# A fused transformer block on eight cores: unread TensorE products left at the start only, heads' norm and residual rewritten, the order of all steps and loads placed anew

## The chip, the cores and the metric

The kernel runs on the 8 cores of one Trainium2 chip. Every core computes the output of its own 128 tokens; nothing is exchanged. The metric is the device time in microseconds of the slowest core. A profile is one execution, and its rows are those of the core that was slowest in it, core 4, unless another core is named. "Strip" below is one unit of 1024x256 weights of the adaptive modulation.

## What is computed

```python
h = modulate(rmsnorm(x, g_pre_mix), sh1, sc1)            # latent tokens; hc: context tokens
q, k, v, gq, gk, gv, gg, zf, zb = split_columns(h @ w_in)
attn = window_attention(rope(q), rope(k), v, k_ctx, v_ctx, sink)
o = gla_chunked(...) + flip(gla_chunked(flip ...))        # gated linear attention, both directions
gla = rmsnorm(o, g_gla_norm) * silu(gg)                   # per head of 64: the heads' norm
y = concatenate([attn, gla]) @ w_out                      # "wo"
x = x + gt1 * rmsnorm(y, g_post_mix)                      # the residual
f = swiglu(modulate(rmsnorm(x, g_pre_ffn), sh2, sc2), w_ffn_in, w_ffn_out)
out = x + gt2 * rmsnorm(f, g_post_ffn)
```

One layer, 1024 latent and 256 context tokens, model width 1024, all in float32. `sh1, sc1, gt1, sh2, sc2, gt2` come from `silu(c) @ w_ada + b_ada`, 24 strips.

## The kernel before

**Tiling.** A core holds ten slots of 128 tokens: its own block, the block ahead, the block behind, two of context, and five far blocks of which it needs only the keys and values of the linear attention. Products are split in three (high x high, low x high, high x low parts), so every weight unit is first split: ScalarE writes the high part (`split`, L1649), VectorE the low one (`split low`, L1888), two halves each.

**Order of work.** Nothing is scheduled at run time. Each engine runs through a list of steps and waits on semaphores. TensorE's list is `STEPS`: all steps sorted by a place from the table `WHEN`. The lists of VectorE, ScalarE and GpSimd (`steps_of`) add an offset for the engine and the kind of step, and one for the single step from the table `MOVED`; the entries of `MOVED` for TensorE ("PE") are read by nothing. SyncE issues the loads in the order of the list `LOADS`, ScalarE those of the later strips (`ada load`).

**The front.** Strips 0 to 7 (`ada`, L1208) give shift and scale of the first norm. Their places are four, so strip u+4 is loaded once strip u is used. `ada turn` (L1250) brings each strip's row into columns, `mod` (VectorE, L1863) makes shift and scale of all eight. Between them TensorE stacks the gates' weights (`gates stack`, L1345), whose parts VectorE then makes (L1948 to L1952), and sums squares of three slots (`stat`, L1259). `h` (L1876) is the modulated input, `proj` q0 (L1277) the first projection, kv (L1287) the next.

**Unread products.** `keep warm` multiplies into a bank that nobody reads. It stands at four places, with the counts of this table:

```python
KEEP_WARM = {"start": 15, "first norm": 6, "mixed": 14, "second norm": 6}
```

"first norm" stands between strip 7 and its turn, "mixed" between the last product of `wo` and the turn of h, "second norm" between the turn of h and the feed-forward. Each is two records of 128x256 in the trace (L1201).

**Heads' norm.** `gla out` g (0 and 1, four heads each): ScalarE squares the result of `inter` g (L1461, L1765), VectorE sums by head (L2127), ScalarE makes the root (L1623, L1625), VectorE multiplies by it (L2130) and by the gate (L2134), then TensorE turns the part of the mix (L1473) for `wo` (L1490). The last far state, `S_dir` (L2111), is spread over the heads (L2119) for `inter` 1.

**Residual and second norm.** `post mix`: ScalarE squares both halves of y (L1778) and makes the root, VectorE adds to x (L2153), ScalarE squares the new x (L1782) and makes its root, VectorE makes a diagonal matrix of it (L2155), and TensorE turns x and scales it by one product with that matrix (`h2 turn`, L1502). VectorE and ScalarE modulate (L2162, L1795) and split (L1790, L2167), and the feed-forward begins (L1516, L1543).

Of the kernel before, what the change touches and what calls it, by code (L numbers as in the profile page):

```python
# [22 lines left out]
ALU = mybir.AluOpType  # L23
# [7 lines left out]
P = 128  # L31
# [139 lines left out]
class InOrder:  # L171
# [14 lines left out]
KEEP_WARM = {"start": 15, "first norm": 6, "mixed": 14, "second norm": 6}  # L186
# [12 lines left out]
    "ACT q split": -2.46,  # L199
    "ACT k turn": -0.23,  # L200
    "ACT q turn": 2.91,
    "ACT score": -0.07,
    "ACT weigh": 0.01,
# [3 lines left out]
    "ACT own sums": 0.27,  # L207
    "ACT own turn": 0.41,
    "ACT mix turn": 0.21,
    "ACT f split": 0.69,  # L210
    "ACT f act": -1.5,
# [4 lines left out]
    "DVE h lo": 0.39,  # L216
# [3 lines left out]
    "DVE q split": 5.34,  # L220
    "DVE score": 0.02,
    "DVE turn": -0.06,
    "DVE z": -0.12,
    "DVE logit": 0.03,
# [15 lines left out]
    "proj kv": (-6.27, 0.1),  # L240
    "proj kv ctx": (5.11, 1.1),
    "proj gkz": (6.96, 0.92),
    "proj gq": (11.44, 1.63),
    "proj gv0": (13.01, 0.91),
    "proj gg0": (17.02, 0.32),
    "proj gv1": (18.96, 1),
    "proj gg1": (23.82, 1.64),
# [4 lines left out]
    "ada turn": (-147.04, 6.38),  # L252
    "square first": (-151.84, 14.52),
    "stat first": (-141.91, 14.83),
    "warm": (-106.2, 1.3),
    "gates stack": (-149.4, 1.03),
    "mod": -108.63,
    "split kv": (-45.62, 0.5),
    "split low kv": (-44.08, 1.0),
    "h 0": (-43.95, 1.04),  # L260
    "h hi 0": (-40.81, 2.35),
    "h lo 0": (-34.72, 1.06),
    "h 1": (-17.51, 0.45),
    "h hi 1": -12.49,
# [3 lines left out]
    "h lo 2": (-10.1, 0.65),  # L268
    "square 3": (-8.27, 1.23),
    "stat 3": (-0.13, 1.81),  # L270
    "h 3": (2.0, 1.0),
    "h hi 3": 3.05,
    "h lo 3": (3.18, 1.3),
    "square 4": -2.59,
    "stat 4": (1.55, 2.44),
    "h 4": (2.9, 0.76),
    "h hi 4": (3.12, 1.74),
# [10 lines left out]
    "attended": (24.68, 0.41),  # L288
    "mix turn": (27.29, 1.81),
    "z near": (8.44, 0.76),  # L290
    "logit near": (9.53, 0.89),
    "suf outside": (16.94, 0.36),
    "suf context": (21.1, 1.32),
    "state near 0": (18.82, 2.62),
    "state near 1": (20.08, 2.78),
    "own sums": (26.41, 1.54),
    "own scale": (28.1, 1.1),
    "own turn": (28.87, 0.69),
    "own spread": (29.56, 0.98),
    "own inner": (30.46, 0.99),  # L300
    "own values": 33.94,
    "gate": (39.2, 1.13),
    "weights": (33.07, 0.56),
    "square": (19.93, 1.0),
    "stat": (20.99, 1.01),
# [6 lines left out]
    "state 0": 33.11,  # L312
    "state 1": (37.59, 1.18),
    "spread 0": (38.8, 1.75),
    "inter 0": (41.64, 1.0),
    "gla out 0": (41.43, 1.8),
    "ada": (2.36, 1.74),
    "ada load": (2.41, 1.74),
    "ada load first": -5.75,
    "ACT ada load": 0,  # L320
    "ada row": (4.04, 1.75),
    "split gkz": (3.24, 0.78),
    "split low gkz": (5.71, 2.12),
    "split gv0": (7.11, 1.31),
    "split low gv0": (10.8, 0.44),
    "split gv1": (12.98, 0.73),
    "split low gv1": (13.05, 0.53),
# [3 lines left out]
    "split low gv0 far": (27.37, 0.01),  # L331
# [4 lines left out]
    "split wo1": (38.15, 1.06),  # L336
    "split low wo1": (39.73, 0.63),
    "spread 1": (42.42, 1.51),
    "split wo2": (38.76, 1.34),
    "split low wo2": (42.72, 0.78),  # L340
    "mix turn 1": (42.74, 1.35),
    "wo 0": (41.3, 1.5),
    "inter 1": (44.05, 0.79),
    "wo 1": (45.06, 0.83),
    "gla out 1": (43.16, 0.45),
    "split wo3": (44.71, 1.33),
    "split low wo3": (44.41, 1.19),
# [1993 lines left out]
```

## Time and profile before

| | us |
|---|---|
| median of 3 runs | 396.19 (395.4 to 396.22) |
| the profiled execution's own time | 395.71 |
| its span on the slowest core, core 4 | 393.9 |
| spans of all cores | 389.8 to 393.9 |
| TensorE busy (matmul) | 364.7 |
| VectorE busy | 231.6 |
| ScalarE busy | 208.5 |

The page shows an execution in these parts: busy time of each engine, the span in 40 slices, the chain of work that ended last, and the costliest groups of instructions. The chain goes over TensorE for 89% of the span, a transfer of strips for 3%, VectorE for 3%. The timeline lists instructions in order of time, with the idle time of the engine before them and who ended it in brackets.

### The profile page before, as it was taken

The numbers are of one execution on the slowest core, as the hardware profiler recorded it, in microseconds if no ns is written. First come the engines' busy times: TensorE is split into PE (matmuls) and PEld (weight loads), VectorE is DVE, ScalarE is ACT, GpSimd is POOL, SyncE is SP. The second block draws the span as 40 slices with busy tenths as digits, with TensorE's granted clock in tenths as the row PEclk, the third lists the DMA queues.
The fourth block names the chain that finished last, engine by engine and source line by source line (L and its number), as shares of the span: only waits on it lengthen the run. The fifth ranks groups of instructions, "written<-read, shape, count | busy, mean of one in ns | idle before, by whom it ended". The sixth has DMA issues, their size and how long they took to land.

```text
span 393.9 us, 6461 instructions; the slowest of 8 cores (389.8 to 393.9 us)
## 1 busy us (share of the span) xinstructions
PE 364.7 (93%) x2546; PEld 303.7 (77%) x2546; DVE 231.6 (59%) x351; ACT 208.5 (53%) x353; POOL 32.9 (8%) x86
## 2 busy tenths in 40 slices
PE   8399697999999999998899899997999999999993
PEld 6167496699888988887788678985888888888872
DVE  0005677642323245798867377436749888788873
ACT  2123576423473233777784532324588777677562
POOL 1000002971100000000113100000000000000000
PEclk9759989699999999999899999998999999999999
DMA  7999999963683236668700502219899999999501
GB/s 186 313 347 305 294 296 275 291 223 116 250 270 108 106 108 221 209 226 290 247 0 2 213 2 76 88 41 310 328 327 334 343 340 349 341 339 349 227 0 53
DMA packets 13625, 86.13 MB, mean 219 GB/s; under 512 B 1907, under 2 KB 2171, under 8 KB 4124
## 3 DMA queue, kind: packets, MB, share of 16 engines
q1 hardware_dynamic: 11284, 68.95, 53.1%
q10 hardware_dynamic: 2312, 16.78, 12.3%
q8 instruction: 20, 0.33, 0.3%
q14 instruction: 9, 0.07, 0.1%
HBM read 85.20 MB, written 0.52 MB: 218 GB/s over the span
## 4 chain that ended last, share of the span: by engine, by line
PE 89%; DMA 3%; DVE 3%; issue 2%; ACT 1%; SPq 0%; DVEq 0%; ACTq 0%
PE ps L1287 27%; PE ps L1516 16%; PE ps L1543 8%; PE ps L1208 6%; PE ps L1277 4%; DMA ada_mem<-in_w_ada 3%; PE ps L1490 3%; PE ps L1201 3%; PE ps L1337 2%; PE ps L1259 2%; PE ps L1234 1%; PE ps L1402 1%; PE ps L1330 1%; PE ps L1250 1%; PE ps L1451 1%
## 5 line engine op out<-in xcount | busy, mean ns | idle before, releaser
L1287 PE MATMUL ps<-arena_r 128*128 128x256 f32 (+1 forms) x840 | 113.6, 293 | 0.0
L1287 PEld LDWEIGHTS ps<-arena_r 128*128 128x128 f32 x840 | 108.0, 194 | 3.6 <-issue 2.9
L2171 DVE TENSOR_TENSOR arena_r<-arena,att_r 128x2048 fp32r<-128x2048 f32 x17 | 38.6, 2284 | 2.3 <-ACT att_r L1807 2.3
L2171 DVE TENSOR_TENSOR arena_r<-arena,ada_mem_r 128x2048 fp32r<-128x2048 f32 x16 | 36.1, 2284 | 1.4 <-ACT ada_mem_r L1807 1.4
L1858 DVE TENSOR_TENSOR arena<-arena,rms 128x1024 f32<-128x1024 f32 x10 | 12.2, 1223 | 40.5 <-ACT rms L1625 40.5
L1516 PE MATMUL ps<-arena_r,gla_mem_r 128*128 128x512 f32 x88 | 34.7, 395 | 0.0
L1807 ACT ACTIVATE att_r<-arena 128x2048 fp32r<-128x2048 f32 x17 | 32.4, 1913 | 3.2 <-PE ps L1543 2.3
L1807 ACT ACTIVATE ada_mem_r<-arena 128x2048 fp32r<-128x2048 f32 x16 | 30.5, 1911 | 2.4 <-PE ps L1543 2.4
L1516 PE MATMUL ps<-ada_mem_r,gla_mem_r 128*128 128x512 f32 x88 | 28.2, 402 | 0.0
L1516 PE MATMUL ps<-att_r,gla_mem_r 128*128 128x512 f32 x88 | 28.1, 400 | 0.0
L1208 PE MATMUL ps<-ada_mem,scol 128*32 128x256 f32 x320 | 23.1, 410 | 5.3 <-DMA ada_mem<-in_w_ada 5.3
L1888 DVE TENSOR_TENSOR arena_r<-arena,arena_r 128x1024 fp32r<-128x1024 f32 (+1 forms) x18 | 21.9, 1255 | 4.7 <-ACT arena_r L1649 4.7
L1277 PE MATMUL ps<-arena,G 128*128 128x256 f32 x80 | 19.9, 406 | 3.9 <-DVE G L1876 3.9
L1649 ACT ACTIVATE arena_r<-arena 128x1024 fp32r<-128x1024 f32 (+1 forms) x18 | 18.4, 1074 | 7.1 <-PE ps L1287 4.8
L1277 PEld LDWEIGHTS ps<-arena,G 128*128 128x128 f32 x80 | 16.0, 204 | 6.4 <-DVE G L1876 4.0
L1516 PEld LDWEIGHTS ps<-arena_r,gla_mem_r 128*128 128x128 f32 x88 | 16.5, 188 | 3.8
L1208 PEld LDWEIGHTS ps<-ada_mem,scol 128*32 128x32 f32 x320 | 8.7, 114 | 13.6 <-DMA ada_mem<-in_w_ada 6.2
L1516 PEld LDWEIGHTS ps<-att_r,gla_mem_r 128*128 128x128 f32 x88 | 16.3, 188 | 3.5
L1516 PEld LDWEIGHTS ps<-ada_mem_r,gla_mem_r 128*128 128x128 f32 x88 | 16.1, 188 | 3.5
L1676 ACT ACTIVATE gla_mem<-ps 128x256 f32<-128x256 f32 x18 | 6.8, 380 | 21.1 <-PE ps L1287 20.7
L1543 PE MATMUL ps<-arena_r,gla_mem_r 128*128 128x512 f32 x44 | 17.4, 394 | 0.0
L1543 PE MATMUL ps<-att_r,gla_mem_r 128*128 128x512 f32 x48 | 15.1, 396 | 0.9 <-DVE gla_mem_r L2179 0.9
(235 smaller groups left out, 592.4 us busy)
## 6 DMA issues: line engine op xcount, KB each, us to landing
arena<-in_w_ffn_in SPq DMA_DIRECT2D x22, 1024.0 KB, 12.5
ada_mem<-in_w_ada ACTq DMA_DIRECT2D x16, 1024.0 KB, 6.5
arena<-in_w_ffn_out SPq DMA_DIRECT2D x11, 1024.0 KB, 12.6
arena<-in_x_slots SPq DMA_DIRECT2D x10, 512.0 KB, 9.4
arena<-in_w_ada SPq DMA_DIRECT2D x4, 1024.0 KB, 7.3
ada_mem<-in_w_ada SPq DMA_DIRECT2D x4, 1024.0 KB, 12.9
arena<-in_w_gv SPq DMA_DIRECT2D x4, 1024.0 KB, 8.8
arena<-in_w_wo SPq DMA_DIRECT2D x3, 1024.0 KB, 6.2
```

The lines of the kernel that those rows point to most:

```text
L1201: pe.matmul(own_ps[:, 0:NARROW], a, b, start=True, stop=True)
L1208: mm = pe.matmul(out[j * STRIP:(j + 1) * STRIP, :], scol[:, k, shift:shift + STRIP], tile[:, k, :], start=(n == 0), stop=(n == KT // STRIP ...
L1277: mm = pe.matmul(ps[:, p % 2, 0:n], h_own[:, k, :], place(UNIT_PLACE[u], n, arena)[:, k, :], start=(k == 0), stop=(k == KT - 1))
L1287: mm = pe.matmul(ps[:, p % 2, 0:n], x[:, b, k, :], w[:, k, :], start=(m == 0), stop=(m == 3 * KT - 1))
L1490: mm = pe.matmul(ps[:, 2 + n, :], mixT[:, x, k, :], w[:, t, n * 512:(n + 1) * 512], start=(k == 0 and i == 0), stop=(k == KT - 1 and i == 2))
L1516: mm = pe.matmul(ps[:, j % 2, :], x[:, t, :], w[:, k, :], start=(t == 0 and m == 0), stop=(t == KT - 1 and m == 2))
L1543: mm = pe.matmul(ps[:, 4 + n, :], aT[:, j % 4, x, t, :], w[:, t, n * 512:(n + 1) * 512], start=(j == 0 and t == 0 and m == 0), stop=(j == ...
L1649: act.activation(high_of(u)[:, 4 * k:4 * k + 4, :], place(UNIT_PLACE[u], WIDTH[u], arena)[:, 4 * k:4 * k + 4, :], ACT.Copy).then_inc(w_hi. ...
L1807: act.activation(f_high[F_HIGH[unit]], f_raw[F_PLACE[unit]], ACT.Copy).then_inc(f_hi.sem, 1)
L1858: dve.tensor_tensor(x, x, rms[:, n % 2, :].unsqueeze(1).broadcast_to([P, KT, P]), ALU.mult).then_inc(normed.sem, 1)
L1888: dve.tensor_tensor(low, raw, high_of(u)[:, 4 * k:4 * k + 4, :].bitcast(F32), ALU.subtract).then_inc(w_lo.sem, 1)
L2171: dve.tensor_tensor(f_low[F_PLACE[unit]], f_raw[F_PLACE[unit]], f_high[F_HIGH[unit]].bitcast(F32), ALU.subtract).then_inc(f_lo.sem, 1)
```

## The change

`KEEP_WARM` keeps 12 products at the start and none elsewhere. The heads' norm multiplies by the gate first and by the root second. The residual is added, and the new x squared, in halves; the two sums of squares are added by VectorE. All places and the order of the loads are set anew: some 160 entries of `WHEN` and `MOVED` are new or other than before.

```diff
-KEEP_WARM = {"start": 15, "first norm": 6, "mixed": 14, "second norm": 6}
+KEEP_WARM = {"start": 12, "first norm": 0, "mixed": 0, "second norm": 0}
...
-    "split low kv": (-44.08, 1.0),
+    "split low kv": (-61.59, 1.6),
...
-    ('DVE', 'stat', 1): 14.07,
+    ('DVE', 'stat', 1): 16.083,
...
 LOADS = [
-    ("constant", "cols"), ("ada", 2), ("ada", 0), ("ada", 1), ("constant", "sink"), ("constant", "identity"),
-    ("x", OWN), ("x", PREV), ("constant", "gates2"), ("x", NEXT), ("ada", 3), ("ada", 4),
-    ("constant", "gain"), ("ada", 5), ("ada", 6), ("ada", 7), ("unit", "kv"), ("constant", "bias"),
+    ("constant", "cols"), ("x", PREV), ("ada", 0), ("ada", 2), ("constant", "identity"), ("x", OWN),
+    ("ada", 1), ("constant", "gates2"), ("x", NEXT), ("ada", 3), ("ada", 4), ("ada", 5),
+    ("constant", "sink"), ("constant", "gain"), ("ada", 6), ("ada", 7), ("unit", "kv"), ("unit", "q0"),
...
-            act.wait_ge(x2_ready.sem, 1)
-            act.activation(scrap, x_own[:, :], ACT.Square, accum_out=stats[:, 2:3]).then_inc(x2_root.sem, 1)
-            act.wait_ge(x2_root.sem, 1)
+            for n in range(2):
+                act.wait_ge(x2_ready.sem, n + 1)
+                half = slice(n * D // 2, (n + 1) * D // 2)
+                act.activation(scrap[:, half], x_own[:, half], ACT.Square, accum_out=stats[:, 2 + 4 * n:3 + 4 * n]).then_inc(y_squared.sem, 1)
+            act.wait_ge(y_summed.sem, 2)
             root(stats[:, 2:3], stats[:, 3:4], D).then_inc(x2_root.sem, 1)
...
-            dve.wait_ge(gla_root.sem, gla_root.at(g))
             m = mix[:, 512 + g * 256:512 + (g + 1) * 256]
...
+            dve.wait_ge(gated.sem, 1)
+            dve.tensor_tensor(m, own_ps[:, cut], gg_own[:, cut], ALU.mult).then_inc(gla_taken.sem, 1)
+            dve.wait_ge(gla_taken.sem, gla_taken.at(g))
+            dve.wait_ge(gla_root.sem, gla_root.at(g))
...
+            dve.tensor_tensor(m, m, gss[:, 1, heads].unsqueeze(2).broadcast_to([P, 4, HEAD]), ALU.mult).then_inc(gla_mixed.sem, 1)
...
-            dve.scalar_tensor_tensor(x_own[:, :], work[:, :], stats[:, 1:2], x_own[:, :], ALU.mult, ALU.add).then_inc(x2_ready.sem, 1)
-            dve.wait_ge(x2_root.sem, 2)
+            for n in range(2):
+                half = slice(n * D // 2, (n + 1) * D // 2)
+                dve.scalar_tensor_tensor(x_own[:, half], work[:, half], stats[:, 1:2], x_own[:, half], ALU.mult, ALU.add).then_inc(x2_ready.sem, 1)
+            dve.wait_ge(y_squared.sem, 4)
+            dve.tensor_tensor(stats[:, 2:3], stats[:, 2:3], stats[:, 6:7], ALU.add).then_inc(y_summed.sem, 1)
+            dve.wait_ge(x2_root.sem, 1)
```

SyncE's first issues before (`in_w_ada` are strips, 2, 0 and 1 first; `in_x_slots` tiles of x):

```order
L1130 DMA cols<-in_cols 128x80
L1116 DMA arena<-in_w_ada 128x2048
L1116 DMA ada_mem<-in_w_ada 128x2048 x2
L1140 DMA sink<-in_attn_sink 128x8
L1132 DMA con<-in_consts 128x260
L1109 DMA arena<-in_x_slots 128x1024 x2
L1138 DMA gla_mem<-in_gates 33x512
```

and now (the lines of the code lie 22 further down):

```order
L1152 DMA cols<-in_cols 128x80
L1131 DMA arena<-in_x_slots 128x1024
L1138 DMA ada_mem<-in_w_ada 128x2048
L1138 DMA arena<-in_w_ada 128x2048
L1154 DMA con<-in_consts 128x260
L1131 DMA arena<-in_x_slots 128x1024
L1138 DMA ada_mem<-in_w_ada 128x2048
L1160 DMA gla_mem<-in_gates 33x512
```

Strip 1, the last `ada_mem` row, has moved behind two tiles of x and the identity; the gates' constant stands behind the same loads as before.

TensorE behind the last product of `wo`, before (L1201 are unread products, L1502 the turn of h, L1516 the feed-forward):

```order
L1490 MATMUL ps<-arena_r,keyT 128x512 x13
L1201 MATMUL ps<-con 128x256 x14
L1502 MATMUL ps<-gla_mem,att 128x128 x8
L1201 MATMUL ps<-con 128x256 x6
L1516 MATMUL ps<-att_r,gla_mem_r 128x512 x2
```

and now:

```order
L1512 MATMUL ps<-arena_r,keyT 128x512 x13
L1524 MATMUL ps<-gla_mem,att 128x128 x8
L1538 MATMUL ps<-att_r,gla_mem_r 128x512 x2
```

Nothing is left between the three stages. Elsewhere TensorE's list is nearly the old one: a few products of the attention, the states and the projections changed places with a neighbour.

VectorE at the heads' norm, before (S_dir: states; gss: sum and root by head; L2119 the spreading):

```order
L2111 SCALAR_TENSOR_TENSOR S_dir<-ps,dec,S_dir 128x64 x2
L2127 TENSOR_REDUCE gss<-gla_mem 128x4
L2130 TENSOR_TENSOR mix<-ps,gss 128x256
L2134 TENSOR_TENSOR mix<-mix,gg_own 128x256
L2119 TENSOR_TENSOR att<-S_dir,con 128x256 x2
```

and now:

```order
L2151 TENSOR_REDUCE gss<-gla_mem 128x4
L2154 TENSOR_TENSOR mix<-ps,gg_own 128x256
L2158 TENSOR_TENSOR mix<-mix,gss 128x256
L2135 SCALAR_TENSOR_TENSOR S_dir<-ps,dec,S_dir 128x64 x2
L2143 TENSOR_TENSOR att<-S_dir,con 128x256 x2
```

The last state now comes behind the norm of the first four heads, ahead of its spreading as before. In the front VectorE normalises two slots ahead of the gates' parts, where it was one.

## Rows read from the trace of the kernel before

**Rows 1.** The page: the span, TensorE's busy time, and the transfer row of its 40 slices.
```profile
span 393.9 us, 6461 instructions; the slowest of 8 cores (389.8 to 393.9 us)
...
PE 364.7 (93%) x2546; PEld 303.7 (77%) x2546; DVE 231.6 (59%) x351; ACT 208.5 (53%) x353; POOL 32.9 (8%) x86
...
GB/s 186 313 347 305 294 296 275 291 223 116 250 270 108 106 108 221 209 226 290 247 0 2 213 2 76 88 41 310 328 327 334 343 340 349 341 339 349 227 0 53
```

**Rows 2.** The list of the cores: span and mean granted clock.
```profile
core 4: 393.9 us, clock 0.960
...
core 7: 392.0 us, clock 0.972
```

**Rows 3.** Timeline of core 4, SyncE's issue of strips 6 and 7 (start, length, engine, line, operation).
```profile
26.55 4.42 SPq L1116 DMA_DIRECT2D arena<-in_w_ada  x2
```

**Rows 4.** Timeline of core 4, TensorE's first strips and the gates' products.
```profile
15.71 1.93 PE L1208 MATMUL ps<-ada_mem,scol 128*32 128x256 f32 x16 [2.52 <-DMA ada_mem<-in_w_ada]
...
19.98 2.00 PE L1345 MATMUL ps<-gla_mem 33*102 33x512 f32 x2 [2.33 <-issue]
```

**Rows 5.** Timeline of core 4 around the first modulation.
```profile
40.91 2.86 PE L1201 MATMUL ps<-con 128*128 128x256 f32 x12
...
42.54 2.00 ACT L1649 ACTIVATE arena_r<-arena 128x1024 fp32r<-128x1024 f32 x2 [1.10 <-DMA arena<-in_w_kv]
...
44.15 0.19 DVE L1863 TENSOR_TENSOR B<-ps,cols 128x32 f32<-128x32 f32 x1 [2.44 <-PE ps L1250]
...
44.58 2.36 DVE L1888 TENSOR_TENSOR arena_r<-arena,arena_r 128x1024 fp32r<-128x1024 f32 x2
...
46.86 1.10 DVE L1876 TENSOR_SCALAR G<-arena,A,B 128x128 f32<-128x128 f32 x4
...
48.02 5.41 PE L1277 MATMUL ps<-arena,G 128*128 128x256 f32 x16 [3.91 <-DVE G L1876]
```

**Rows 6.** Timeline of core 4, heads' norm of the first four heads.
```profile
269.17 0.42 DVE L2130 TENSOR_TENSOR mix<-ps,gss 128x256 f32<-128x256 f32 x1 [0.60 <-ACT gss L1625]
...
269.98 0.75 DVE L2119 TENSOR_TENSOR att<-S_dir,con 128x256 f32<-128x256 f32 x2
...
270.12 0.45 PE L1473 MATMUL ps<-con,mix 128*128 128x128 f32 x2 [2.41 <-DVE mix L2134]
...
270.78 2.08 PE L1461 MATMUL ps<-att 128*128 128x256 f32 x4 [0.22 <-DVE att L2119]
```

**Rows 7.** Timeline of core 4 behind the last product of wo.
```profile
282.08 6.21 PE L1201 MATMUL ps<-con 128*128 128x256 f32 x28
...
284.71 1.28 DVE L2153 SCALAR_TENSOR_TENSOR att<-gla_mem,stats,att 128x1024 f32<-128x1024 f32 x1
286.03 1.06 ACT L1782 ACTIVATE gla_mem<-att 128x1024 f32<-128x1024 f32 x1 [1.42 <-DVE att L2153]
...
288.12 2.04 PE L1502 MATMUL ps<-gla_mem,att 128*128 128x128 f32 x16
...
290.01 2.76 PE L1201 MATMUL ps<-con 128*128 128x256 f32 x12
...
291.44 0.69 DVE L2167 TENSOR_TENSOR gla_mem_r<-gla_mem,gla_mem_r 128x512 fp32r<-128x512 f32 x1 [0.76 <-ACT gla_mem_r L1790]
...
292.41 0.81 PE L1516 MATMUL ps<-att_r,gla_mem_r 128*128 128x512 f32 x2
```

**Rows 8.** Stretches of core 4: busy PE, PEld, DVE, ACT, POOL; granted clock; DMA share, GB/s.
```profile
48.50:52.00 3.50, 3.50 (x11) 2.72 (x10) 2.74 (x7) 3.50 (x9) 0.00 (x0) 0.51 1.03 234
...
270.50:273.50 3.00, 2.78 (x7) 2.19 (x7) 2.19 (x4) 2.66 (x4) 0.00 (x0) 0.50 0.99 300
282.10:296.50 14.40, 14.40 (x74) 12.48 (x73) 9.18 (x14) 10.02 (x17) 0.00 (x0) 1.00 0.92 303
```

**Rows 9.** Timeline of core 7, the same two waits for the mix.
```profile
268.90 1.13 PE L1461 MATMUL ps<-att 128*128 128x256 f32 x4 [0.23 <-DVE att L2119]
...
274.30 0.44 PE L1473 MATMUL ps<-con,mix 128*128 128x128 f32 x2 [1.47 <-DVE mix L2134]
```

More of the change, by code:

```diff
@@ L206 @@
     "ACT state": -0.01,
-    "ACT own sums": 0.27,
-    "ACT own turn": 0.41,
+    "ACT own sums": 0.47,
+    "ACT own turn": 0.44,
     "ACT mix turn": 0.21,
     "ACT f split": 0.69,
-    "ACT f act": -1.5,
+    "ACT f act": -1.59,
     "ACT f turn": 0.23,
@@ L251 @@
     "ada first": (-158.63, 7.38),
[L252 removed]
+    "ada turn": (-146.48, 6.38),
     "square first": (-151.84, 14.52),
[L254 removed]
+    "stat first": (-141.93, 14.83),
     "warm": (-106.2, 1.3),
[L256 removed]
+    "gates stack": (-149.4, 0.65),
     "mod": -108.63,
[L258 to L261 removed]
+    "split kv": (-45.72, 0.51),
+    "split low kv": (-61.59, 1.6),
+    "h 0": (-43.86, 1.04),
+    "h hi 0": (-40.81, 2.6),
     "h lo 0": (-34.72, 1.06),
[L263 to L264 removed]
+    "h 1": (-19.64, 0.45),
+    "h hi 1": -12.98,
     "h lo 1": (-10.22, 2.29),
@@ L311 @@
     "suf": 28.42,
-    "state 0": 33.11,
+    "state 0": 33.12,
     "state 1": (37.59, 1.18),
     "spread 0": (38.8, 1.75),
-    "inter 0": (41.64, 1.0),
-    "gla out 0": (41.43, 1.8),
+    "inter 0": (41.87, 0.87),
+    "gla out 0": (41.43, 1.96),
     "ada": (2.36, 1.74),
     "ada load": (2.41, 1.74),
-    "ada load first": -5.75,
+    "ada load first": -6.42,
     "ACT ada load": 0,
     "ada row": (4.04, 1.75),
-    "split gkz": (3.24, 0.78),
-    "split low gkz": (5.71, 2.12),
-    "split gv0": (7.11, 1.31),
+    "split gkz": (3.23, 0.09),
+    "split low gkz": (5.7, 2.12),
+    "split gv0": (7.11, 1.28),
     "split low gv0": (10.8, 0.44),
-    "split gv1": (12.98, 0.73),
-    "split low gv1": (13.05, 0.53),
+    "split gv1": (12.98, 0.53),
+    "split low gv1": (13.82, 0.53),
     "split gkz far": (23.27, 1.1),
@@ L330 @@
     "split gv0 far": (25.62, 0.01),
-    "split low gv0 far": (27.37, 0.01),
+    "split low gv0 far": (27.37, 0.15),
     "split gv1 far": (29.8, 0.63),
@@ L395 @@
     ('ACT', 'gate'): -9.906,
-    ('ACT', 'gates stack'): 7.59,
+    ('ACT', 'gates stack'): 7.44,
     ('ACT', 'h hi', 1): 16.94,
@@ L414 @@
     ('ACT', 'mix turn', 1): -0.1,
-    ('ACT', 'out'): 0.076,
-    ('ACT', 'own sums'): 0.557,
+    ('ACT', 'mix turn', 2): 1.61,
+    ('ACT', 'out'): 0.086,
+    ('ACT', 'own sums'): 0.264,
     ('ACT', 'own turn'): -0.44,
-    ('ACT', 'proj', 'gg0', 1): 0.45,
+    ('ACT', 'proj', 'gg0', 1): 0.22,
     ('ACT', 'proj', 'gg1', 1): 0.083,
-    ('ACT', 'proj', 'gkz far', 7): 0.73,
-    ('ACT', 'proj', 'gkz far', 8): 0.033,
+    ('ACT', 'proj', 'gkz far', 7): 0.377,
+    ('ACT', 'proj', 'gkz far', 8): 0.123,
+    ('ACT', 'proj', 'gkz far', 9): 0.95,
     ('ACT', 'proj', 'gkz', 0): 0.913,
@@ L513 @@
     ('DVE', 'own inner', 1): -1.01,
-    ('DVE', 'own inner', 3): -0.39,
-    ('DVE', 'own spread', 0): -0.273,
+    ('DVE', 'own inner', 3): -0.58,
+    ('DVE', 'own spread', 0): -0.7,
     ('DVE', 'own spread', 1): -1.203,
@@ L525 @@
     ('DVE', 'split low', 'gv0 far'): -0.973,
-    ('DVE', 'split low', 'gv0'): -4.03,
+    ('DVE', 'split low', 'gv0'): -2.47,
     ('DVE', 'split low', 'gv1 far'): -0.373,
@@ L582 @@
     ('PE', 'f in', 9, 0): -2.05,
-    ('PE', 'gates stack'): -0.9,
+    ('PE', 'gates stack'): -9.19,
     ('PE', 'h2 turn'): 46.81,
-    ('PE', 'inter', 0): -0.48,
-    ('PE', 'inter', 1): 0.053,
+    ('PE', 'inter', 0): -0.75,
+    ('PE', 'inter', 1): 1.013,
     ('PE', 'k turn', 1): -0.56,
-    ('PE', 'k turn', 2): 0.3,
+    ('PE', 'k turn', 2): -0.927,
     ('PE', 'k turn', 3): -0.46,
-    ('PE', 'k turn', 4): -0.81,
-    ('PE', 'keep warm', 'first norm'): -8.167,
+    ('PE', 'k turn', 4): -0.19,
+    ('PE', 'keep warm', 'first norm'): 3.823,
     ('PE', 'keep warm', 'mixed'): -5.673,
```

236 lines of the change are left out of this document (126 added, 110 removed).

## The prediction

> **What bounds the kernel now.** I read the page first. TensorE is busy for 93% of the 393.9 us span of core 4, the slowest core, and its mean granted clock is 0.960 of the full level [rows 1, 2]. The chain that ended last is almost all TensorE. So time is gained or lost in two ways only: TensorE stands still, or it works at the lower of its two clock levels. The list of the cores says how much that second way matters: core 4 ends 1.9 us behind core 7, though both run the same program, and its mean clock is lower [rows 2]. The 2.4 us wait of [rows 6] was followed by a low stretch on core 4 (0.50 in [rows 8], 1.2 GHz instead of 2.4) and by none on core 7: there the four products of the same line took 1.13 us [rows 9], against 2.08 us on core 4 [rows 6]. A wait thus costs its own length, and on some cores half of a low stretch behind it as well.
>
> The change touches four places, and I read the timeline of each.
>
> **Front: loads and the first modulation.** SyncE issues the loads in order; a strip waits until TensorE has used the strip before it in its place: strips 6 and 7, issued from 26.55 on, wait for the use of strips 2 and 3, and the weights of kv are issued behind them, at 31.0 [rows 3]. TensorE waited for strip 1 until 15.71 and for the gates' constant until 19.98 [rows 4]. In the new list 1.13 MB more lie ahead of strip 1 (two tiles of x and the identity: 0.5 + 0.5 + 0.13), and just as many bytes as before ahead of the gates' constant. At the 313 GB/s of the second slice [rows 1] strip 1 lands 1.13/0.313 = 3.6 us later, at 19.3. Its 1.93 us [rows 4] then run from 19.3 to 21.2, and the gates' products start at 21.2 instead of 19.98: all behind them, the use of strip 2 among it, is 1.2 us late, and with it the issue of the loads up to kv. I take kv's landing as 1.2 us later too (0 is the lower bound, if the transfers that are under way were what limited it; twice as much, 2.4, the upper, if the transfer engines run dry for as long again).
>
> The six unread products at 40.91 took 2.86 us and stood ahead of the last turn of strips, so the modulation on VectorE came at 44.15 [rows 5]. Without them (12 records of 215 ns, 2.6 us by their own spacing) it can come 2.6 - 1.2 = 1.4 us earlier, at 42.8. But the first projection also needs the weights: ScalarE began their split at 42.54, VectorE takes 2.36 us for the low parts and 1.10 us for its half of h, and these come in this order on VectorE [rows 5]. With the modulation out of the way the chain is 1.0 (first half of the split) + 2.36 + 1.10 + 0.1 = 4.6 us behind the landing: 42.54 + 1.2 + 4.6 = 48.3, against 48.02 now. **Front: +0.3 us**, bounds -0.9 (kv lands as now: 47.1) and +1.5. The move of the gates' work on VectorE behind the second normalisation, seen in the order, costs nothing: the last turn of strips still waits for them, but these six small operations have several us between the second normalisation and that turn, and VectorE was idle for 2.44 us ahead of 44.15 [rows 5]. Three of fifteen products fewer at the start cost nothing either: TensorE waits for data behind them, 2.52 us for strip 1 alone [rows 4], and that covers what a lower clock adds to strip 0. The first projection ran at the low level already (0.51 from 48.5 to 52.0, [rows 8]), so I charge nothing more for the longer idle time ahead of it.
>
> **Heads' norm.** At 267.70 TensorE stops until 270.12 for the first four heads [rows 6]. Now the gate is multiplied in while ScalarE makes the root, so one of two operations of 0.42 us and its hand-over, 0.46 us, leaves this wait; the sum of squares also comes ahead of the last state on VectorE instead of behind it. But TensorE's next product (270.78) needs that state, spread over the heads from 269.98 on for 0.75 us [rows 6], and on VectorE all these operations come ahead of the spreading in either order, but for the hand-overs. **-0.1 us** on core 4, and at most the 0.46. For the last four heads core 4 had no wait, since its products ran slowly there; where the clock stayed up, as on core 7, there was a wait of 1.47 us [rows 9], of which 0.6 us would go. ScalarE splits weights of "wo" and of the feed-forward ahead of two copies of the turned mix; these copies are wanted at the third and fourth group of "wo", over 1 us later, so nothing.
>
> **Residual and second norm.** Square and accumulator read of 1024 elements took 1.16 us behind an addition of 1.28 us; in halves the square of the first lies beside the addition of the second. The last half's square takes just over half of the 1.06 us, with its read 0.7 [rows 7], plus an addition of 0.15 us and a hand-over of 0.1: the root begins 0.95 us behind the addition instead of 1.16 + 0.02. With the first half's square a little in its way **-0.1 us**, bounds -0.25 and +0.1.
>
> **The unread products behind the mix.** Fourteen of them filled TensorE from 282.08 to 288.29, while the vector engines made the two norms; they delayed nothing, as the turn of h waited at 288.12 for VectorE [rows 7]. Six more at 290.01 reach to 292.77, and the feed-forward, whose operand was ready at 292.13, started at 292.41 [rows 7]: 0.2 us to be gained. What they bought is the clock: 1.00 from 282.1 to 296.5 [rows 8]. Without them TensorE stands still for 5.9 us. A gap of 2.4 us was enough for a low stretch [rows 6, 8], so I expect the turn of h at 1.2 GHz on every core. Its 16 records took 2.04 us [rows 7]; the first half, for which VectorE waits, doubles from some 0.95 to 1.9: **+0.9 us**. Then comes a second gap, from 291.9 (288.1 and twice 1.9) to 293.1 (292.13 and the 0.9), and the feed-forward. It is TensorE-bound to the end, so each low microsecond there costs half of one. A low stretch here lasted 3.5 us [rows 8]; if such a one falls into the feed-forward the cost is **+1.7 us**, if none does, 0. Eight cores meet it at their own moments and the slowest counts, so I take 1.7.
>
> The sum on the profiled execution: 395.71 + 0.3 - 0.1 - 0.1 - 0.2 + 0.9 + 1.7 = 398.2 us. That execution lies 0.5 us below the median shown (396.19), within their spread; I keep the sum.
>
> The first stage speaks against my charge for the clock: with the six products in place the first projection still ran low [rows 5, 8]. If the unread products were as useless behind the mix, the sum would be 395.71 + 0.3 - 0.1 - 0.1 - 0.2 = 395.6. The Trainium skill says in "TensorE: Matmul & The Clock Gate", section "HAM oscillation — how this bites in real kernels", that it is the wait itself that makes the work behind it run cold; by that rule the six products could not help, because 3.9 us of waiting came after them, while the fourteen filled the gap itself, and the sum stays at 398.2.
>
> **Rivals.**
> (a) *Faster.* kv lands as early as now and the modulation, freed from the six products, is no longer last: -0.9 instead of +0.3, and on the core that ends last no low stretch reaches the feed-forward: 395.71 - 0.9 - 0.1 - 0.1 - 0.2 + 0.9 = 395.3. For it: on cores where the clock stayed up the heads' norm gives 0.6 us more. Against it: the strip that now lands late gates the loads ahead of kv. It decides from a landing of kv below 42.5. Chance 0.17.
> (b) *No change.* Front as forecast, low stretch over before the feed-forward: 395.71 + 0.3 - 0.4 + 0.9 = 396.5; or the clock does not fall at all: 395.6. Chance 0.21.
> (c) *Slower still.* TensorE's work at 21 to 28 us is thinner than before and its clock, low from 14 us on, comes back one stretch later: 1.7 us more in the front, 399.9. Chance 0.15.
> (d) My forecast, 398.2: chance 0.47.
> That the unread products are really gone is seen in the order: no row of them is left behind the first.
>
> **How the numbers follow.** About 0.2% is what a measurement of this kernel can tell from no change, here 0.8 us: below 395.4 is faster, above 397.0 slower. Cases c and d are slower: 0.62. Case b is the same: 0.21. Case a is faster: 0.17. The forecast is 398.2. Each case spreads by some 0.8 us, since many small steps in the middle (the order of single copies between 100 and 260 us) were moved, to which I give no sign. The range from 395.2 to 400.0 leaves out the lower half of case a and the upper half of case c.
>
> **What would show it.** The profile after: first projection (16 records of 128x256) starting at 48.3, kv's split at 43.7; the idle time of TensorE ahead of the first turn of the mix 1.7 us instead of 2.4; 5.8 us idle behind "wo"; the turn of h taking 3.7 us; the first products of the feed-forward at 0.5 clock on some cores. I am wrong if the turn of h takes 1.9 us, if no core shows a low clock behind it, or if the first projection starts before 47.

## The result and the profile after

The changed kernel takes 398.64 us (median of 9 runs, 396.51 to 399.45) against 395.52 for the kernel before (9 runs, 394.05 to 398.67): ratio 1.0064 with a 95% interval of [1.0034, 1.0094]. It is slower, by less than 1%. The forecast was 398.2 us; the sum behind it had two large errors of opposite sign, which the experiments below separate.
The profiled execution took 398.84 us. The page of the kernel after, its span and TensorE's busy time:

```profile
span 397.0 us, 6351 instructions; the slowest of 8 cores (389.8 to 397.0 us)
...
PE 358.7 (90%) x2488; PEld 297.2 (75%) x2488; DVE 231.8 (58%) x353; ACT 207.2 (52%) x355; POOL 29.8 (8%) x86
```

The list of its cores, span and mean granted clock:

```profile
core 3: 397.0 us, clock 0.939
...
core 6: 396.0 us, clock 0.943
```

TensorE is busy 6.0 us less than in [rows 1], and the core ends 3.1 us later. Core 3 is now the slowest, and the cores lie 7.2 us apart, where they lay 4.1 apart.

**The front.** Timeline of core 3 after, TensorE (start, length, engine, line, operation, idle time before and who ended it):

```profile
19.65 1.93 PE L1230 MATMUL ps<-ada_mem,scol 128*32 128x256 f32 x16 [8.16 <-DMA ada_mem<-in_w_ada]
21.51 2.03 PE L1367 MATMUL ps<-gla_mem 33*102 33x512 f32 x2
...
50.15 1.22 PE L1299 MATMUL ps<-arena,G 128*128 128x256 f32 x2 [4.92 <-DVE G L1900]
```

ScalarE on the same core, ahead of the first projection:

```profile
44.12 0.38 ACT L1596 ACTIVATE acc<-ps 128x256 f32<-128x256 f32 x1 [2.94 <-PE ps L1230]
44.40 0.36 ACT L1645 ACTIVATE rms<-ps,epsb 128x128 f32<-128x128 f32 x1
44.79 0.31 ACT L1647 ACTIVATE rms<-rms 128x128 f32<-128x128 f32 x1
45.01 1.99 ACT L1671 ACTIVATE arena_r<-arena 128x1024 fp32r<-128x1024 f32 x2
```

And VectorE:

```profile
45.14 1.23 DVE L1882 TENSOR_TENSOR arena<-arena,rms 128x1024 f32<-128x1024 f32 x1 [2.36 <-ACT rms L1647]
46.28 0.18 DVE L1887 TENSOR_TENSOR B<-ps,cols 128x32 f32<-128x32 f32 x1
...
46.71 2.36 DVE L1912 TENSOR_TENSOR arena_r<-arena,arena_r 128x1024 fp32r<-128x1024 f32 x2
```

Strip 1 and the gates' products came 3.9 and 1.5 us later than in [rows 4]. The split of kv's weights (45.01) no longer waits for its transfer, as it did in [rows 5]: it stands behind the third root (44.40 and 44.79), which stands behind the copy of strip 7's row (44.12), for which ScalarE waited 2.94 us. In the kernel before the root came ahead of that copy, here on core 4:

```profile
40.14 0.31 ACT L1625 ACTIVATE rms<-rms 128x128 f32<-128x128 f32 x1
41.05 0.38 ACT L1574 ACTIVATE acc<-ps 128x256 f32<-128x256 f32 x1 [0.60 <-PE ps L1208]
```

VectorE's third normalisation waits for that root and stands ahead of the modulation.

**Heads' norm**, core 3 after, then the second wait on core 7 (another answer of the same view):

```profile
271.69 0.44 PE L1495 MATMUL ps<-con,mix 128*128 128x128 f32 x2 [1.77 <-DVE mix L2158]
272.94 1.62 PE L1483 MATMUL ps<-att 128*128 128x256 f32 x4 [0.81 <-DVE att L2143]
```

```profile
274.44 0.44 PE L1495 MATMUL ps<-con,mix 128*128 128x128 f32 x2 [0.56 <-DVE mix L2158]
```

The wait for the mix fell from 2.41 to 1.77, and the wait for the spread state behind it rose from 0.22 to 0.81 [rows 6]. The second wait of core 7 was 1.47 [rows 9].

**Behind wo**, core 3 after, all three engines:

```profile
289.22 3.75 PE L1524 MATMUL ps<-gla_mem,att 128*128 128x128 f32 x16 [4.93 <-issue]
294.17 1.22 PE L1538 MATMUL ps<-att_r,gla_mem_r 128*128 128x512 f32 x2 [1.20 <-DVE gla_mem_r L2195]
```

```profile
279.60 4.48 DVE L2199 TENSOR_TENSOR arena_r<-arena,att_r 128x2048 fp32r<-128x2048 f32 x2
284.00 0.68 DVE L2174 TENSOR_TENSOR gla_mem<-ps,G 128x512 f32<-128x512 f32 x1
```

Windows of core 3 after (busy PE, PEld, DVE, ACT, POOL; granted clock; DMA share, GB/s):

```profile
288.00:290.00 2.00, 0.78 (x4) 0.81 (x5) 0.45 (x2) 1.74 (x4) 0.00 (x0) 0.50 1.03 377
290.00:294.00 4.00, 2.97 (x14) 2.67 (x13) 1.94 (x5) 1.83 (x5) 0.00 (x0) 0.50 1.00 289
294.00:297.50 3.50, 3.33 (x8) 2.66 (x9) 2.13 (x3) 3.22 (x5) 0.00 (x0) 0.52 0.98 309
```

The turn of h takes 3.75 us instead of 2.04, at clock 0.50 (1.2 GHz), and the first 3.3 us of the feed-forward run at that level too, where [rows 8] has 1.00. But the idle time ahead of the turn is 4.93 us, a microsecond less than was forecast.

### The profile page after: what moved, and what is told of

The parts are those of the page before. It is cut to its first block, busy times and chain, and to the rows that moved or that the text cites. A ratio compares the mean times of both kernels' runs of the same rounds, so it can differ in the third digit from the quotient of the medians.

```text
span 397.0 us, 6351 instructions; the slowest of 8 cores (389.8 to 397.0 us)
## 1 busy us (share of the span) xinstructions
PE 358.7 (90%) x2488; PEld 297.2 (75%) x2488; DVE 231.8 (58%) x353; ACT 207.2 (52%) x355; POOL 29.8 (8%) x86
## 4 chain that ended last, share of the span: by engine, by line
PE 82%; DMA 6%; DVE 4%; issue 3%; ACT 2%; SPq 1%; DVEq 0%; ACTq 0%
PE ps L1309 27%; PE ps L1538 16%; PE ps L1565 8%; PE ps L1230 5%; DMA ada_mem<-in_w_ada 4%; PE ps L1299 3%; PE ps L1512 3%; DMA arena<-in_w_gv 3%; PE ps L1281 2%; PE ps L1359 2%; PE ps L1256 1%; PE ps L1352 1%; PE ps L1473 1%; PE ps L1461 1%; PE ps L1424 1%
## 5 line engine op out<-in xcount | busy, mean ns | idle before, releaser
L1831 ACT ACTIVATE att_r<-arena 128x2048 fp32r<-128x2048 f32 x17 | 32.5, 1913 | 5.5 <-PE ps L1538 3.1
L1831 ACT ACTIVATE ada_mem_r<-arena 128x2048 fp32r<-128x2048 f32 x16 | 30.5, 1911 | 3.3 <-PE ps L1565 2.4
L1538 PE MATMUL ps<-att_r,gla_mem_r 128*128 128x512 f32 x88 | 29.1, 412 | 1.2 <-DVE gla_mem_r L2195 1.2
L1944 DVE TENSOR_REDUCE mx<-ps 128x1 f32<-128x640 f32 x8 | 6.6, 822 | 19.3 <-PE ps L1343 19.3
```

What stands on the lines that cost most here:

```text
L1538: mm = pe.matmul(ps[:, j % 2, :], x[:, t, :], w[:, k, :], start=(t == 0 and m == 0), stop=(t == KT - 1 and m == 2))
L1831: act.activation(f_high[F_HIGH[unit]], f_raw[F_PLACE[unit]], ACT.Copy).then_inc(f_hi.sem, 1)
```

## The experiments

Each kernel is read at milestones up to the feed-forward, as a mean over the eight cores of one profiled execution; cores held back between the milestones are left out, and named. Where a mean span is given, it is that of the cores with a mean clock above 0.93 over all executions, with its standard error (every core counted as independent of the others). All columns are us: start of the gates' products, of kv's split and of the first projection; from the last product of wo to the feed-forward; the turn of h; the length of the feed-forward on cores that were not held back.

| kernel | gates | kv split | first proj. | wo to FFN | turn | feed-forward |
|---|---|---|---|---|---|---|
| before | 19.36 | 41.88 | 47.96 | 10.18 | 2.05 | 96.0 on 8 cores |
| after | 20.84 | 43.95 | 49.09 | 9.89 | 3.71 | 96.0 on 5, 97.3 to 97.5 on 3 |
| a_mixed | 21.08 | 44.17 | 49.31 | 10.07 | 1.95 | 96.0 on 2 |
| b_no_mixed | 19.38 | 41.71 | 48.07 | 10.89 | 3.67 | - |
| a_loads | 19.54 | 43.03 | 48.17 | 9.89 | 3.71 | 95.9 and 97.4 |
| b_no_first | 19.39 | 41.69 | 46.36 | 10.19 | 2.05 | 96.0 on 8 |
| b_best | 19.55 | 41.84 | 46.53 | 10.08 | 1.96 | 96.0 on 8 |
| a_root | 21.06 | 43.65 | 48.39 | 9.89 | 3.71 | 95.9 on 2, 97.3 to 97.8 on 4 |
| b_loads | 20.94 | 43.36 | 49.91 | 10.18 | 2.05 | 96.0 on 6 |
| a_fix | 19.43 | 42.27 | 46.96 | 10.07 | 1.95 | 96.0 on 8 |
| b_turn2 | 19.27 | 41.51 | 47.53 | 9.98 | 3.75 | - |
| a_eleven | 20.90 | 44.22 | 49.35 | 8.99 (5 cores) | 2.05 | - |
| best11 | 19.37 | 42.20 | 46.91 | 8.97 | 2.05 | - |
| best11_again | 19.56 | 41.73 | 46.37 | 8.98 (4 cores) | 2.05 | - |

Kernels with the same front differ by up to 0.5 us in the first projection's mean (47.96, 48.07 and 47.53; 49.09, 49.31 and 49.35); the column behind wo repeats within 0.04.

**1. Unread products put back in the changed kernel (a_mixed).**

```diff
-KEEP_WARM = {"start": 12, "first norm": 0, "mixed": 0, "second norm": 0}
+KEEP_WARM = {"start": 12, "first norm": 0, "mixed": 14, "second norm": 6}
```

> The changed kernel with the 14 unread products behind the mix and the 6 ahead of the feed-forward put back. Only unread products are added. My theory (they hold the clock): the turn of h takes 1.9 to 2.1 us again instead of 3.7 on every core, TensorE's last product of wo to the first of the feed-forward is 0.65 us shorter on every core, and no core has a low stretch in the feed-forward, whose length is 96.0 us on all eight instead of 97.4 on three. Time: 0.7 to 2.1 us below the changed kernel, so about 396.5 to 398, still 1 us above the kernel before, because the front is as late. Rival (the products are useless behind the mix, everything lies in the order and the loads): turn of h and feed-forward as in the changed kernel, 398.6.

The clock is as expected: turn 1.95 us, no low stretch on the two cores whose feed-forward can be read. The other number is a miss: from wo to the feed-forward it takes 10.07 us, not 9.2; that is 0.18 more than without the products. Core 3 of a_mixed:

```profile
281.25 6.21 PE L1223 MATMUL ps<-con 128*128 128x256 f32 x28
287.29 1.95 PE L1524 MATMUL ps<-gla_mem,att 128*128 128x128 f32 x16
...
291.48 0.81 PE L1538 MATMUL ps<-att_r,gla_mem_r 128*128 128x512 f32 x2
```

The fourteen products take 6.21 us, but in the changed kernel the turn could start after 4.93. They now hold TensorE beyond the wait that they fill. Mean span of the cores not held back: 393.5 +- 0.24 (60 cores) against 391.9 +- 0.23 for the kernel before, measured with it, and 393.1 +- 0.25 for the changed kernel in its own nine runs. So the 0.7 to 2.1 us that were expected in time are a miss as well. Putting the products back does not mend the kernel.

**2. The same products taken out of the kernel before (b_no_mixed).** `"mixed": 0, "second norm": 0`.

> The kernel before without the 14 and 6 unread products behind the mix; the 15 and 6 of the front stay. My theory: turn of h 3.7 us on every core, feed-forward starts 0.65 us later behind wo on every core, and on two or three cores a low stretch adds 1.4 us to the feed-forward. Time 0.7 to 2.1 us above the kernel before, ratio 1.002 to 1.005. Rival (useless): turn of h 2.0 us, no difference, ratio 1.000. Second rival (noise of low stretches alone decides the slowest core): feed-forward lengths of 96 and 97.4 us appear in both kernels.

From wo to the feed-forward 10.89 instead of 10.18, +0.71; ratio 1.0048 [1.0017, 1.0078]. Core 3, timeline and window:

```profile
286.35 3.75 PE L1502 MATMUL ps<-gla_mem,att 128*128 128x128 f32 x16 [5.94 <-issue]
291.31 0.74 PE L1516 MATMUL ps<-att_r,gla_mem_r 128*128 128x512 f32 x2 [1.20 <-DVE gla_mem_r L2167]
```

```profile
286.40:290.10 3.70, 3.70 (x16) 3.41 (x16) 1.37 (x4) 1.53 (x2) 0.00 (x0) 0.50 1.05 343
```

This removal costs what I had worked out. The idle time is 5.94 us here and 4.93 in the changed kernel, so something else in the change is worth 1.0 us. All its cores were held back later in the feed-forward, but alike, so that the low stretch at its start shows: cores 1, 4 and 7 begin it at 0.50 and need 109.1 to 109.4 us for it, the five others begin it at 1.00 and need 107.4 to 107.8. Cores 1 and 0, the first 3 us:

```profile
291.35:294.35 3.00, 3.00 (x7) 2.43 (x8) 1.69 (x2) 2.97 (x4) 0.00 (x0) 0.50 1.03 330
```

```profile
293.90:296.90 3.00, 3.00 (x13) 2.47 (x14) 1.68 (x2) 2.97 (x4) 0.00 (x0) 1.00 0.99 303
```

That is the second cost of the missing products, 1.3 us or more on three cores of eight. The mean span is 394.2 +- 0.5 (20 cores) against 391.9 +- 0.2, a loss of 2.3; the milestones and the low stretch account for some 1.3 of it as a mean over the cores, and the rest isn't explained.

**3. Which part made the wait 1 us shorter (b_turn2)?** The order of ScalarE before and now, around the second four heads (L1625 or L1647 root; L1773 or L1795 copy of the turned mix; L1807 or L1831 first splits of the feed-forward's weights):

```order
L1625 ACTIVATE gss<-gss 128x4
L1773 ACTIVATE keyT<-ps 128x256
L1807 ACTIVATE att_r<-arena 128x2048 x2
```

```order
L1647 ACTIVATE gss<-gss 128x4
L1831 ACTIVATE att_r<-arena 128x2048
L1795 ACTIVATE keyT<-ps 128x256
L1831 ACTIVATE att_r<-arena 128x2048
```

One entry of the table does it. The edit, on top of b_no_mixed:

```diff
-    ('ACT', 'mix turn', 1): -0.1,
+    ('ACT', 'mix turn', 1): -0.1, ('ACT', 'mix turn', 2): 1.61,
```

> The kernel before without the 14 and 6 unread products behind the mix (as b_no_mixed), and with that one entry of the new table, ScalarE's second copy of the turned mix behind the first split of the feed-forward's weights. My theory (this one moved copy, not the halves, made the wait behind wo 1.0 us shorter in the changed kernel): last product of wo to the feed-forward 10.0 us instead of b_no_mixed's 10.89, and 0.1 above the changed kernel's 9.89, which the halves account for. Rival (the halves of the residual did it): 10.8 to 10.9.

9.98 us: -0.91 for this one copy, and the 0.09 that are left to the changed kernel's 9.89 are the halves. In the kernel before ScalarE waited for TensorE's turn of the mix (1.45 us) before it split; now it splits in that wait, and VectorE's low parts follow. Core 4 of the kernel before:

```profile
276.67 0.38 ACT L1773 ACTIVATE keyT<-ps 128x256 fp32r<-128x256 f32 x1 [1.45 <-PE ps L1473]
276.95 3.71 ACT L1807 ACTIVATE att_r<-arena 128x2048 fp32r<-128x2048 f32 x2
...
278.89 4.49 DVE L2171 TENSOR_TENSOR arena_r<-arena,att_r 128x2048 fp32r<-128x2048 f32 x2 [1.38 <-ACT att_r L1807]
```

Core 3 of b_turn2:

```profile
289.43 1.90 ACT L1807 ACTIVATE att_r<-arena 128x2048 fp32r<-128x2048 f32 x1
...
291.24 0.36 ACT L1773 ACTIVATE keyT<-ps 128x256 fp32r<-128x256 f32 x1
...
291.97 4.49 DVE L2171 TENSOR_TENSOR arena_r<-arena,att_r 128x2048 fp32r<-128x2048 f32 x2
296.38 0.69 DVE L2150 TENSOR_TENSOR gla_mem<-ps,G 128x512 f32<-128x512 f32 x1
...
301.56 3.75 PE L1502 MATMUL ps<-gla_mem,att 128*128 128x128 f32 x16 [5.03 <-issue]
```

VectorE's 4.49 us of low parts stood ahead of y times gain (L2150) and were its last obstacle; they begin without a wait here, and after a wait of 1.38 us for ScalarE in the kernel before.

**4. Fewer unread products (a_eleven, best11, best11_again).** a_eleven is the changed kernel with `"mixed": 11, "second norm": 5`. best11 is b_best (below) with the entry of b_turn2 and the same two counts.

> The changed kernel with 11 and 5 unread products behind the mix. My theory: last product of wo to the turn of h 4.95 us, as in the changed kernel, the turn 2.0 us instead of 3.7, to the feed-forward 9.0 to 9.2 us instead of 9.89 (and of 10.07 with 14 and 6), and a feed-forward of 96.0 us on every core instead of 97.4 on some. So 0.8 us below the changed kernel on every core, 2.2 on those with the low stretch. Rival: the clock falls all the same, 9.7 or more.

> Both changed parts and the front of b_best, with one more entry of the new table, the place of ScalarE's second copy of the turned mix (L1773) behind the first split of the feed-forward's weights, and with 11 and 5 unread products behind the mix in the place of 14 and 6. My theory (that entry frees VectorE 0.9 us earlier for y times gain, and 14 products then hold TensorE beyond the point at which the turn's operand is ready): last product of wo to the turn of h 4.95 us instead of 5.88, to the feed-forward 9.0 to 9.2 instead of 10.08, the turn 2.0 us, the feed-forward 96.0 on every core; 1 us below b_best. Rival (fewer products let the clock fall): turn over 2.1 us on some cores, or a feed-forward of 97.4.

> The same kernel as best11, once more, for its time: the cores of best11 were held back by a lower clock in the feed-forward as those of the kernel before in the same call were. Theory: 1.6 us less in the front and 1.2 behind wo than the kernel before, so 2.5 to 3 us below it where neither is held back, ratio about 0.993. Rival (the slowest core is set by the scatter of low stretches in the middle, and gains at two places do not reach it): 0.998 or more.

Core 4 of a_eleven:

```profile
280.85 4.91 PE L1223 MATMUL ps<-con 128*128 128x256 f32 x22
285.96 2.05 PE L1524 MATMUL ps<-gla_mem,att 128*128 128x128 f32 x16 [0.20 <-DVE gla_mem L2183]
287.85 2.32 PE L1223 MATMUL ps<-con 128*128 128x256 f32 x10
290.02 0.73 PE L1538 MATMUL ps<-att_r,gla_mem_r 128*128 128x512 f32 x2
```

Eleven products take 4.91 us and end 0.2 us before the turn's operand is ready; the clock stays up. 8.97 to 8.99 us from wo to the feed-forward in all three (left out: cores 2, 3 and 7 of a_eleven, 0 to 3 of best11_again), 1.2 less than before. The slowest-core times were 422.56 us (best11) and 423.65 (a_eleven) against 424.43 for the kernel before, and 423.13 (best11_again) against 424.54, with cores held back in every execution, so they settle nothing; no interval is to be had, and the ratio of 0.993 that was expected isn't shown. Among cores held back alike (mean clock 0.88 to 0.93) best11 has 399.4 +- 0.3 against 402.9 +- 0.5, and best11_again 400.5 +- 0.5 against 404.1 +- 0.4; among those at 0.83 to 0.87 it is 420.4 against 421.3, and 419.2 against 421.9. So the mean of its cores gains, by 0.9 to 3.6 us; the milestones alone give 1.0 to 1.6 in the front and 1.2 behind wo. a_eleven, with the late front of the changed kernel, has 403.8 +- 0.4 and 420.9 +- 0.5 in these two groups, no gain on the kernel before (402.9 and 421.3).

**5. The front: loads (a_loads, b_loads).** `LOADS` of the kernel before put into the changed kernel, and the new one into the kernel before.

> The changed kernel with the old order of loads. My theory (strip 1 behind two tiles of x delays all behind it): the gates' products start at 19.3 again instead of 20.8 (mean of the cores), kv's split at 42.0 instead of 43.9, and the first projection at 47.1 instead of 49.1, since neither the late landing nor the six products hold it; the time is 1 to 2 us lower. Rival (the delay comes from the changed order of ScalarE and VectorE in the front, the gates' stack and the squares ahead of the copies of the strips' rows): kv's split stays at 43.5 or later, the first projection at 48.7 or later, the time the same.

> The kernel before with the new order of loads alone. My theory (strip 1 behind two tiles of x): gates' products at 20.7 instead of 19.4 (mean of the cores), kv's split 0.9 us later than 42.0, and the first projection up to 0.9 later than 48.0, less where the modulation was last. Time up to 0.9 us above the kernel before. Rival (loads change nothing, all of the front's delay is in the order of steps): kv's split at 42.0, first projection 48.0, ratio 1.000.

The gates' products moved by 1.3 and 1.6 us, as expected. The first projection came 1.1 us earlier in a_loads (48.17 against a mean of 49.25 of the three kernels with that front), a full microsecond short of what I expected; in b_loads it came 2.1 later (49.91 against 47.85), twice as much as I expected. In b_loads on core 4 TensorE waited for strip 1 for 7.04 us instead of the 2.52 of [rows 4]:

```profile
18.68 1.93 PE L1208 MATMUL ps<-ada_mem,scol 128*32 128x256 f32 x16 [7.04 <-DMA ada_mem<-in_w_ada]
```

Only two of its eight cores wait for kv's transfer, so the loads act by what TensorE does late, and not by kv's landing. The mean span of b_loads is 393.4 +- 0.3 against 391.8 +- 0.3: the loads alone cost the kernel before 1.6 us. That of a_loads is 393.4 +- 0.8, too coarse to show the gain of 1 to 2 us that was expected. The loads are a cause, then, but in the changed kernel something else comes last as well.

**6. One root on ScalarE (a_root).**

```diff
-    ('ACT', 'stat', 2): 5.473,
+    ('ACT', 'stat', 2): 5.3,
```

> The changed kernel with one step moved on ScalarE alone: the third root of the front (L1645, L1647) comes ahead of the copy of strip 7's row, as before. My theory (the first half of kv's split, L1671, stands behind that root, which stands behind the copy, and VectorE's third normalisation behind the root keeps the modulation back by 1.2 us): kv's split starts right behind the copy, at 43.3 (mean) instead of 43.95, the modulation 1.1 us earlier, the first projection at 48.4 instead of 49.1. Time 0.4 to 1 us below the changed kernel. Rival (the landing of kv's weights holds the split): split still at 43.9, with a wait for the transfer, first projection at 48.9 or later.

kv's split at 43.65 and the first projection at 48.39, 0.86 us earlier than 49.25. ScalarE and VectorE on core 3 of a_root:

```profile
42.00 0.37 ACT L1645 ACTIVATE rms<-ps,epsb 128x128 f32<-128x128 f32 x1 [1.63 <-PE ps L1281]
42.40 0.31 ACT L1647 ACTIVATE rms<-rms 128x128 f32<-128x128 f32 x1
43.31 0.39 ACT L1596 ACTIVATE acc<-ps 128x256 f32<-128x256 f32 x1 [0.60 <-PE ps L1230]
43.59 1.99 ACT L1671 ACTIVATE arena_r<-arena 128x1024 fp32r<-128x1024 f32 x2
```

```profile
42.74 1.23 DVE L1882 TENSOR_TENSOR arena<-arena,rms 128x1024 f32<-128x1024 f32 x1 [0.77 <-ACT rms L1647]
44.46 0.19 DVE L1887 TENSOR_TENSOR B<-ps,cols 128x32 f32<-128x32 f32 x1 [0.49 <-PE ps L1272]
```

The root now runs in ScalarE's wait for strip 7, and the split follows the copy at once. There is still no wait for kv's transfer, here or on any other core, so its landing is not what holds the front; the rival is out. The mean span (393.3 +- 0.5) is too coarse to show the gain.

**7. The front without the six products (b_no_first, b_best).** b_no_first is the kernel before with `"first norm": 0`; b_best has the new heads' norm and the residual by halves as well, with the state kept ahead of the norm.

> The kernel before without the 6 unread products ahead of the first modulation. My theory: the modulation comes 2.4 us earlier, kv's split where it was (42.0), and the first projection then hangs on the split, 4.6 to 5.2 us behind it: 46.9 to 47.2 instead of 48.0. Time 0.8 to 1.1 us lower. Rival (the products hold the clock for what follows them): the first projection starts earlier, but its 16 records take longer, or the low stretch that covers it starts earlier and lasts longer, and the time is the same.

> The kernel before without the 6 unread products ahead of the first modulation, with the heads' norm in the new order and the residual by halves; the 15 products at the start and the 14 and 6 behind the mix stay. My theory: the first projection starts at 46.4 (mean of the cores) instead of 48.0, the heads' norm waits 0 to 0.5 us less, the turn of h takes 2.0 us and the feed-forward 96 us on every core. Time 1.5 to 2 us below the kernel before, ratio 0.995 to 0.996, and about 4.5 below the changed kernel. Rival (the front is hidden or the scatter of low stretches gives it back): ratio 0.999 or more.

The first projection starts at 46.36 and 46.53. That is 1.3 to 1.5 us earlier, for b_no_first more than expected: with the modulation out of the way the rest hangs on kv's split 4.7 us before, which waited for its transfer on seven of these sixteen cores only (by 0.4 to 1.6 us). Mean spans of cores not held back: 390.3 +- 0.4 against 391.9 +- 0.2, and 389.8 +- 0.3 against 391.8 +- 0.3. b_best's own contribution can be seen in two places. At the heads' norm TensorE waits 2.02 us and then 0.23 on all eight cores (2.41 and 0.23 in b_no_first), a gain of 0.39, where the changed kernel gains 0.05; and behind wo 10.08 instead of 10.19.

**8. All that was found, undone (a_fix).** The changed kernel with the old loads, the root ahead of strip 7's copy, and 14 and 6 products behind the mix.

> The changed kernel with the old order of loads, the third root ahead of strip 7's copy, and the 14 and 6 unread products behind the mix; none ahead of the first modulation. My theory (these three are the whole loss and the rest of the new table costs nothing): first projection at 47.0 to 47.4, turn of h 2.0 us, feed-forward 96 us on every core, time 1 us or so below the kernel before, ratio 0.997. Rival (the new places in the middle cost something of their own): the time from the first projection's start to the turn of h is longer than in the kernel before by 0.5 us or more, and the ratio is 1.000 or above.

First projection 46.96, feed-forward 96.0 on all eight cores, mean span 392.0 +- 0.4 against 391.8 +- 0.3: the loss is gone, the hoped-for gain is not there. From the first projection to the end of wo it took 233.3 us, against 231.7 in the kernel before and 231.8 in the changed one. So the rival's number came true. The changed kernel has the same new places in the middle and no such loss, so they alone are not the cause. Two more things speak for scatter: a_loads, with the same pairing of new places and old loads, took 232.4, and executions with the same places and loads in the middle lie 0.6 to 0.8 us apart (after and a_mixed 231.8, a_root 232.6; before 231.7, b_no_mixed 232.3), single cores of one execution up to 6. One execution each can't decide it; it stays open.

## Why the forecast held, and where its sum did not

The time and the sign came out as forecast. The sum did not, step by step:

- **Front, forecast +0.3: wrong.** By the first projection's start (47.85 before, 49.25 now, means over three kernels each) it is +1.4. The runs share it out: without the six products -1.3 (46.54, mean of b_no_first, b_best and the two of best11), the other new places +0.4 (a_fix 46.96), the loads +1.4 (a_root 48.39), the third root +0.9. The 0.4 and the difference of a_fix to a_root hang on single executions whose fronts repeat within 0.5 us, and in the kernel before the loads cost 2.1. I had taken -1.4 for the products, which is right. The step that failed is "kv's landing 1.2 us later ... the chain is 4.6 us behind the landing": kv's split did not wait for its landing at all, but for ScalarE's own queue. I had read the order of VectorE there and not that of ScalarE, on which the root had changed places with the copy of strip 7's row. The upper bound, +1.5, holds for the mean of the cores; on the core that ended last the projection came at 50.15 instead of 48.02, which is +2.1.
- **Low clock at the first projection, forecast nothing more.** The low stretch there lasted 3.4 us on five cores and 6.8 on three before, and 6.8 on all eight after. Part of a microsecond is lost here, which I left out; the middle as a whole (231.71 and 231.81 us) doesn't show it.
- **Heads' norm, forecast -0.1: right**, -0.05. The idle time ahead of the first turn of the mix is 1.77 (forecast 1.7). The reason, that all these operations come ahead of the spreading "in either order", was only half of it: they do in b_best as well, which keeps the last state ahead of the norm and gains 0.39. In the changed kernel the state stands between the norm and the spreading, and that gives the gain back. The second wait of core 7 gives 0.9 instead of the 0.6 forecast.
- **Residual by halves, forecast -0.1: right** (b_turn2 to the changed kernel 0.09; b_no_first to b_best 0.11).
- **ScalarE's two copies of the turned mix, forecast "nothing": wrong, and the second largest term, -0.9.** I looked at who waits for the moved copies, not at what they had kept waiting: the splits behind them, VectorE's low parts behind those, and the residual behind these.
- **Unread products behind the mix, forecast +0.9 - 0.2: right in the kernel before**, +0.71 (b_no_mixed). In the changed kernel, where the wait is only 4.93 us, taking out the fourteen is by itself a gain of 0.18 (a_mixed), because they outlast it. That they "delayed nothing" holds with the old place of the copy only.
- **Low stretch in the feed-forward, forecast +1.7: 1.3 to 1.5**, on three cores of eight in the profiled execution, among them the two that end last; in a_root up to 1.8, on four cores of six. On all 40 cores of the kernels with 14 products that could be read it is 0. The clock was low on all eight cores behind the wait, as forecast; the rival "the clock does not fall" is out. The Trainium skill says in "TensorE: Matmul & The Clock Gate", section "HAM oscillation — how this bites in real kernels", that a wait ahead of a burst of matmuls makes the burst start cold. This trace agrees, with 3.75 us for the turn at 0.50 behind 4.93 us of idle time.

For the slowest cores of the two profiled executions (core 4, then core 3) the parts add up: first projection +2.13 (48.02 to 50.15), middle -0.09, wo to feed-forward -0.28, feed-forward +1.32, in all +3.08 of the 3.1 us between the spans. That it was this core which had both the latest front and a low stretch in the feed-forward is seen, not explained. As a mean over the cores the loss is 1.4 us, half of what the slowest core shows.

So the forecast's time owes something to luck: the front was missed by +1.1 us and the moved copy by -0.9, and the two nearly cancel. What was foreseen rightly is the low clock behind wo and its price.

## What to carry to other kernels

When a step changes places in an in-order queue, ask for both sides: who waits for the step, and what it had kept waiting behind its own wait; here the second question was worth 0.9 us in each of two places, once as a loss and once as a gain. Filler work that keeps the clock up has to be cut to the length of the wait which it fills: each time the wait gets shorter, count again (eleven instead of fourteen gave 1.1 us, none gave 0.2 there, and cost the low stretch). And compare milestones on all cores, not the slowest core alone, when a random part of the time is as large as the effect.

## What was not expected of the hardware

Low stretches behind the wait came in three lengths on the eight cores of one execution: 3.4 us (cores 1, 5 and 7), 6.8 (0 and 4) and 10.2 (2, 3 and 6), though the program and the idle time (4.92 to 4.99 us) are the same on all; only the longest reach the feed-forward.

Six unread products that end 3.9 us ahead of the next work do not keep the low stretch away: it comes at the first projection on every core with them. But it is the short one more often. It lasts 6.8 us instead of 3.4 on 9 of 24 cores with them (before, b_no_mixed, b_turn2) and on 25 of 32 without (b_no_first, b_best, best11, best11_again). A price for that cannot be seen: from the first projection to the end of wo it takes 231.7 us before and 231.9 in b_no_first and b_best.
